# Down halves of one expert's run placed between the gate and up halves of the next

## What was changed

The experts are run in nine windows. The first has the 28 gate and up units of expert 0. The next seven, a loop, have the gate and up units of expert j and the down units of expert j-1, in each chunk in the order G0, G1, D0, U0, U1, D1. The last has the 14 down units of expert 7. The loads are issued in the same order. Number, size and buffering of the units and their matmuls are the same. Around them: the transposed products go to the two banks of PSUM that the up products use (2 and 3), the fold of a half-filled tile goes back into its own gate bank, and the four output banks hold the down sums through a whole window. Since `ea_hi` and `ea_lo` are in use by then, the output goes to a float32 tile `y` of its own and is scattered by float32 matmuls, four of them in class 0 and 1 and eight in class 2 and 3 (sixteen rounded ones before); the 0/1 matrix for it is kept in two copies. The gather for the next expert stands at the last two units of a window, with ScalarE emptying the bank of the high part and VectorE that of the low part (ScalarE both before). The diff, cut to its core:

```diff
-LEAD = 2
-GATHERS, GATHER_AT = 8, 4 * EC + 3
+GATHERS = 8
+UP = ("G0", "G1", "U0", "U1")
+DOWN = ("D0", "D1")
+FIRST = [(c, k) for c in range(EC) for k in UP]
+BODY = [(c, k) for c in range(EC) for k in ("G0", "G1", "D0", "U0", "U1", "D1")]
+TAIL = [(c, k) for c in range(EC) for k in DOWN]
+PICK_AT = 3
...
-            put_r = sb("put_r", [P, 2, T, P], F32R, moe)
+            put_a = sb("put_a", [P, 2, T, P], F32, moe)
+            put_b = sb("put_b", [P, 2, T, P], F32, moe)
+            y = sb("y", [P, 2, D], F32, moe)
...
-            def load_rest(j, e, u0, u1):
-                for u in range(u0, u1):
-                    load_half(gm(j, u), (G_MOE + u) % RAW, *expert_src(e, u % JOB))
-
-            with sp_.Fori(0, N_EXP - 1) as j:
-                load_rest(j, j, RAW, JOB)
-                load_rest(j, j + 1, JOB, JOB + RAW)
-            load_rest(N_EXP - 1, N_EXP - 1, RAW, JOB)
-            sp_.wait_ge(pe_half, gm(N_EXP - 1, JOB - 4))
...
+            def load_window(j, units):
+                for i, (c, k) in enumerate(units):
+                    e = j if k in UP else j - 1
+                    load_half(gm(j, units, i), at(units, i) % RAW, *expert_src(e, c, k))
+                    if units is FIRST and i == 0:
+                        sp_.wait_ge(S["od_lo"], T)
+                        sp_.dma_start(gain_row[:], w["od_norm_ffn"].broadcast_to([P, D])).then_inc(S["grow_in"], 16)
+                        sp_.dma_start(router[:],
+                                      w["od_router"][0].rearrange("(k p) e -> p k e", p=P)).then_inc(S["router_in"], 16)
+
+            load_window(0, FIRST)
+            with sp_.Fori(1, N_EXP) as j:
+                load_window(j, BODY)
+            load_window(N_EXP, TAIL)
...
+        def turned_chunk(units, i):
+
+            c, k = units[i]
+            if units is BODY:
+                return c if k == "D1" else None
+            if units is FIRST:
+                return c - 1 if k == "G0" and c else EC - 1 if i == len(FIRST) - 1 else None
+
+        def pick_turned(units, c, k):
+            return k == "G0" and c == (0 if units is FIRST else 2)
+
+        def pieces(units, i):
+
+            if units is FIRST and i == len(FIRST) - 1:
+                return range(4)
+            if units is BODY and i >= len(BODY) - 2:
+                return ((0,), (1, 2, 3))[i - len(BODY) + 2]
+            return ()
+
+        def each_window(eng, window):
+
+            window(0, FIRST)
+            with nc.Fori(1, N_EXP, engines=[eng.engine], hint_back_edge=True) as j:
+                window(j, BODY)
+            window(N_EXP, TAIL)
...
+            def outputs(down, g):
+
+                with act.If(down > 1):
+                    act.wait_ge(pe_half, g + 1)
                     for h in range(2):
...
+                        act.copy(y[:, 1, h * C:(h + 1) * C], ps[:, Y_BANK[1][h], :])
+                act.wait_ge(pe_half, g + 1)
+                for h in range(2):
+                    last = act.copy(y[:, 0, h * C:(h + 1) * C], ps[:, Y_BANK[0][h], :])
+                last.then_inc(S["y_ev"], 1)
...
+            def window(j, units):
                 act.activation(std[:, NORMS, 0:1], eps[:], ACT.Silu)
-                cls, whole = class_of(act, j), whole_of(act, j)
-                for u in range(JOB):
-                    step(j, u, cls, whole, last)
-
-            each_expert(act, expert)
+                if units is not TAIL:
+                    cls, whole = class_of(act, j), whole_of(act, j)
+                if units is not FIRST:
+                    down = class_of(act, j - 1)
+                for i, (c, k) in enumerate(units):
+                    g, n = gm(j, units, i), at(units, i + RING)
+                    if k == "G1":
+                        gate_out(j, c, cls, g)
+                    if units is not TAIL or i + RING < len(TAIL):
+                        hi(gm(j, units, i + RING), n % RAW, n % RING, 16 * (JOB // RAW) * j + 16 * (n // RAW + 1))
+                    if k == "U0":
+                        folded_out(j, c, cls, whole)
+                    if pick_turned(units, c, k):
+                        act.wait_ge(S["pt_mm"], j + 1)
+                        act.copy(put_b[:], ps[:, 3, :].rearrange("p (n t s) -> p n t s", n=2, t=T)).then_inc(S["pt_ev"], 1)
+                    if (units is BODY and (c, k) == (0, "U1")) or (units is TAIL and i == 0):
+                        act.wait_ge(S["sc_mm"], 4 * j)
+                        act.copy(put_a[:], put_b[:]).then_inc(S["put_mv"], 1)
+                    if len(pieces(units, i)):
+                        with unless_done(act, j):
+                            for p in pieces(units, i):
+                                gathered(j + 1, p)
+                    if turned_chunk(units, i) is not None:
+                        turned_high(j, turned_chunk(units, i), cls)
+                    if (c, k) == (EC - 1, "D1"):
+                        outputs(down, g)
+
+            each_window(act, window)
...
+            def gathered_low(e, p):
+                dve.wait_ge(S["ga_mm"], GATHERS * e + (2 * p + 2))
+                dve.tensor_copy(g_lo[:, 2 * p:2 * p + 2, :],
+                                ps[:, 1, :].rearrange("p (k s) -> p k s", k=2)).then_inc(S["ga_lo"], 1)
...
+            def window(j, units):
+                if units is not TAIL:
+                    cls = class_of(dve, j)
+                for i, (c, k) in enumerate(units):
+                    g, n = gm(j, units, i), at(units, i + RING)
+                    if k == "U1":
+                        product(j, c, cls, g)
+                    if units is TAIL and i == 0:
+                        add_outputs(j)
+                    if units is not TAIL or i + RING < len(TAIL):
+                        lo(gm(j, units, i + RING), n % RAW, n % RING)
+                    if units is BODY and (c, k) == (0, "G0"):
+                        add_outputs(j)
+                    if units is not TAIL and (c, k) == (PICK_AT, "G0"):
+                        with unless_done(dve, j):
+                            dve.wait_ge(S["pt_mm"], j + 1)
+                            make_pick(j + 1)
+                    if len(pieces(units, i)):
+                        with unless_done(dve, j):
+                            for p in pieces(units, i):
+                                gathered_low(j + 1, p)
+                    if turned_chunk(units, i) is not None:
+                        turned_low(j, turned_chunk(units, i), cls)
+
+            each_window(dve, window)
...
+            def gather(e, p, first):
+
+
+                for low in range(2):
+                    if p:
+                        pe.wait_ge(S[("ga_hi", "ga_lo")[low]], 4 * e + p)
+                    elif first is not None:
+                        pe.wait_ge(S["e_silu"], first)
...
-            def unit(j, u, cls):
-                g, r, s = gm(j, u), (G_MOE + u) % RING, (G_MOE + u) % RAW
-                if u < 4 * EC:
-                    c, up = u // 4, u // 2 % 2
-                    if u == 0:
-                        pe.wait_ge(S["ga_ev"], GATHERS * j + GATHERS)
-                    if u % 4 == 0 and c:
+            def up_unit(j, units, i, cls):
+                c, k = units[i]
+                g, n = gm(j, units, i), at(units, i)
+                up, k0 = UP.index(k) // 2, UP.index(k) % 2 * 4
+                if k == "G0":
+                    if c:
                         pe.wait_ge(S["e_silu"], 2 * EC * j + 2 * c)
-                    if u % 4 == 2 and c:
-                        pe.wait_ge(S["e_ufree"], EC * j + c)
-                    bh, bl = cols_view(whi[:, r, :], 4), cols_view(wlo[:, s, :], 4)
-
-                    def cells(t):
-                        rs = slice(t * P, (t + 1) * P)
-                        for k in range(4):
-                            kk = u % 2 * 4 + k
-                            yield (ps[:, 2 * up + t, :], g_hi[:, kk, rs], g_lo[:, kk, rs], bh[:, k, :], bl[:, k, :],
-                                   kk == 0, kk == KD - 1)
-                else:
-                    v = u - 4 * EC
-                    if v == 0:
-                        pe.wait_ge(S["e_silu"], 2 * EC * j + 2 * EC)
+                    else:
+                        pe.wait_ge(S["ga_hi"], 4 * j + 4)
+                        pe.wait_ge(S["ga_lo"], 4 * j + 4)
+                if k == "U0":
+                    if c or units is BODY:
+                        pe.wait_ge(S["e_lo"], EC * j + c)
+                    if pick_turned(units, c, "G0"):
                         pe.wait_ge(S["pt_ev"], j + 1)
-                    pe.wait_ge(S["e_lo"], EC * j + (max(v // 2 + 1, EC - 1) if v == 0 else v // 2 + 1))
-                    bh, bl = cols_view(whi[:, r, :], 2), cols_view(wlo[:, s, :], 2)
...
+            def down_unit(j, units, i, down):
+                c, k = units[i]
+                g, n, v = gm(j, units, i), at(units, i), 2 * c + DOWN.index(k)
+                if v == 0:
```

(173 more changed lines are left out.)

235 lines of the change are left out of this document (78 added, 157 removed).

## What the kernel has to compute

```python
def swiglu(h, w_gate, w_up, w_down):
    return (jax.nn.silu(h @ w_gate) * (h @ w_up)) @ w_down

def moe_swiglu(h, w_router, w_gate, w_up, w_down):
    b, s, d = h.shape
    t = h.reshape(b * s, d)
    logits = (t @ w_router).astype(jnp.float32)
    top_vals, top_idx = lax.top_k(logits, TOP_K)
    gates = jax.nn.softmax(top_vals, axis=-1)
    combine = jnp.sum(jax.nn.one_hot(top_idx, N_EXPERTS, dtype=jnp.float32) * gates[..., None], axis=1)
    combine = combine.astype(t.dtype)
    out = jnp.zeros_like(t)
    for e in range(N_EXPERTS):
        out = out + combine[:, e:e + 1] * swiglu(t, w_gate[e], w_up[e], w_down[e])
    return out.reshape(b, s, d)
```

## The kernel as it stood

| | |
|---|---|
| Time, median of three runs | 1682.28 us (1681.82 to 1685.48) |
| The profiled execution's own time | 1687.94 us, its span 1686.1 us |
| TensorE clock granted, mean | 0.97 |
| Busy: PE / PEld / DVE / ACT | 1586.0 (94%) / 1258.7 (75%) / 1180.9 (70%) / 1029.8 us (61%) |
| Read from HBM | 422.77 MB, 251 GB/s over the span |
| Chain that ended last | PE 76%, ACT 7%, issue 7%, DMA 5%, DVE 4% |

### Its profile

One profiled execution on the slowest core, in us unless ns is written; L12 is line 12 of the kernel. 1 busy time (PEld: TensorE's weight loads), 2 busy tenths in 40 slices (PEclk: granted clock), 3 DMA queues, 4 the chain that ended last, 5 costly groups with the idle time before them and its releaser, 6 DMA issues.

```text
span 1686.1 us, 21503 instructions
## 1 busy us (share of the span) xinstructions
PE 1586.0 (94%) x7183; PEld 1258.7 (75%) x7184; DVE 1180.9 (70%) x971; ACT 1029.8 (61%) x959; POOL 29.4 (2%) x35
## 2 busy tenths in 40 slices
PE   8988999999798999999999999999999999888986
PEld 6767888878477777887678888888888777667764
DVE  4634645457967998879985555455554699998888
ACT  5445534346546887768884444444444588888775
POOL 0000000003300000000000000000000000000000
PEclk9968999999798999999999999999999999999999
DMA  8502555546044999999996666565665799999995
GB/s 308 192 26 62 186 176 175 180 146 225 1 163 145 387 405 377 365 322 340 392 399 199 197 202 213 191 203 195 204 206 188 244 387 405 380 393 396 351 358 217
DMA packets 184408, 425.84 MB, mean 253 GB/s; under 512 B 8196, under 2 KB 11444, under 8 KB 184278
## 3 DMA queue, kind: packets, MB, share of 16 engines
q1 hardware_dynamic: 184278, 423.86, 70.9%
HBM read 422.77 MB, written 1.06 MB: 251 GB/s over the span
## 4 chain that ended last, share of the span: by engine, by line
PE 76%; ACT 7%; issue 7%; DMA 5%; DVE 4%; ACTq 1%; DVEq 1%; SPq 0%
PE ps L1618 14%; PE ps L1633 14%; PE ps L1621 7%; PE ps L1262 6%; PE ps L1260 6%; PE ps L1261 6%; PE ps L1624 5%; PE ps L1630 5%; DMA raw<-in_od_exp_down_dram 4%; ACT whi L483 4%; PE ps L1695 2%; PE ps L1302 1%; DVE wlo L781 1%; PE ps L1677 1%; DVE cv L1014 1%
## 5 line engine op out<-in xcount | busy, mean ns | idle before, releaser
L781 DVE TENSOR_TENSOR wlo<-raw,whi 128x2048 fp32r<-128x2048 f32 x399 | 909.9, 2291 | 385.9 <-ACT whi L483 382.7
L483 ACT CAST whi<-raw 128x2048 fp32r<-128x2048 f32 x399 | 762.1, 1912 | 440.5 <-PE ps L1633 241.7
L1618 PE MATMUL ps<-whi,g_hi 128*128 128x512 f32 x896 | 276.4, 431 | 21.9 <-ACT e_a L740 16.5
L1633 PE MATMUL ps<-wlo,g_hi 128*128 128x512 f32 x896 | 248.4, 399 | 7.9 <-issue 4.8
L1618 PEld LDWEIGHTS ps<-whi,g_hi 128*128 128x128 f32 x896 | 164.8, 191 | 86.0 <-issue 31.2
L1633 PEld LDWEIGHTS ps<-wlo,g_hi 128*128 128x128 f32 x896 | 170.2, 190 | 50.2 <-issue 5.0
L1618 PE MATMUL ps<-whi,ea_hi 128*128 128x512 f32 x448 | 124.8, 400 | 6.7 <-ACT e_a L740 6.1
L1633 PE MATMUL ps<-wlo,ea_hi 128*128 128x512 f32 x448 | 124.8, 400 | 4.1 <-DVE wlo L781 3.6
L1633 PEld LDWEIGHTS ps<-wlo,ea_hi 128*128 128x128 f32 x448 | 83.6, 189 | 29.4 <-DVE wlo L781 10.3
L1618 PEld LDWEIGHTS ps<-whi,ea_hi 128*128 128x128 f32 x448 | 79.9, 190 | 23.9 <-ACT whi L483 8.2
L1621 PE MATMUL ps<-whi,g_lo 128*128 128x512 f32 x336 | 92.9, 398 | 0.0
(11 more groups left out here) (303 smaller groups left out, 2058.8 us busy)
## 6 DMA issues: line engine op xcount, KB each, us to landing
raw<-in_od_exp_gate_dram SPq DMA_DIRECT2D x112, 1024.0 KB, 8.1
raw<-in_od_exp_up_dram SPq DMA_DIRECT2D x112, 1024.0 KB, 7.8
raw<-in_od_exp_down_dram SPq DMA_DIRECT2D x112, 1024.0 KB, 9.2
raw<-in_ev_w_in_dram SPq DMA_DIRECT2D x12, 1024.0 KB, 9.2
raw<-in_ev_ffn_gate_dram SPq DMA_DIRECT2D x11, 1024.0 KB, 5.1
raw<-in_ev_ffn_up_dram SPq DMA_DIRECT2D x11, 1024.0 KB, 5.1
raw<-in_ev_ffn_down_dram SPq DMA_DIRECT2D x11, 1024.0 KB, 4.9
raw<-in_od_w_in_dram SPq DMA_DIRECT2D x10, 1024.0 KB, 5.1
```

Of the source, the lines that this page charges most:

```text
L483: act.copy(whi[:, r, :], raw[:, s, :]).then_inc(hi_done, 1)
L781: dve.tensor_tensor(wlo[:, s, :], raw[:, s, :], whi[:, r, :].bitcast(F32), ALU.subtract).then_inc(lo_done, 1)
L1618: pe.matmul(dst, a_hi, b_hi, start=first, stop=False)
L1633: last = pe.matmul(dst, a_hi, b_lo, start=False, stop=final)
```

## A guess before measuring

TensorE was taken to bound the class 2 stretches and the DMA the class 0 ones. Gains of 13 + 11 + 8, less 10 for gather and scatter, plus 8 from seams, made 30 us less: 1652 us, range 1632 to 1674.

## Measured

New time over old: 1.0595, so slower.

The changed kernel takes 1783.45 us (1780.29 to 1785.76) against 1682.49 us, a ratio of 1.0595 with a 95% interval of 1.0574 to 1.0616: 101 us slower.

A forecast was written before the change was run, and what follows sets the result against it.

The forecast's parts named there:

- The bunched gather, with the scatter: At window ends: TensorE waits for each bank; about 4 us per class 2 window, under 1 in DMA-bound ones, some 10 at most.
- the DMA as the only bound of the class 0 stretches: Class 0 stretches: the DMA sets the pace at 389 GB/s, share 1.05, with VectorE close behind at 47.67 of 50 us.
- The gain of the mix: Light units beside TensorE-bound ones save 13 us in the fourth expert's window, 11 in the sixth's, about 8 around expert 1.
- near balance: Expert 1, class 1, 12 matmuls a unit: mixing with class 0 units can bring its stretches to 387 GB/s, about 8 us.
- Another 8 us from light windows: What is left of the seams in the light windows, spread more evenly, may give a few more; 8 us in the sum.
- The strongest way to the other side: Each chunk's U0 waits for copies in shared banks, 1 us in 56 chunks: over 50 us, about 1700 us; slower given 0.09.
- The float32 scatter: In the windows, counted with the bunched gather as a cost, the two together some 10 us at most.

## Review

### Why the prediction was wrong

The forecast was 1652 us, 30 us less, in a range of 1632 to 1674; the kernel took 1783.45 us, 101 us more than 1682.49.

**The main cause is the passages from one window to the next, for which the forecast had some 10 us in all.** (The nine windows are numbered 0 to 8.) They cost 20 us each beyond the units in them, 140 us in seven; by the same reckoning, an estimate, the passages from expert to expert of the kernel before cost some 45 us, so that the change added about 95. Two things make most of that. The gather for the next expert uses the two gate banks, which come free only in the last chunk of a window, so its 48 matmuls of 0.12 us each stand close together, 12 ahead of the window's last unit and 36 behind it; they pass two banks to and fro with ScalarE and VectorE, and the casts of units soon stop. And TensorE's loop turns back right behind it, with one microsecond of work queued, so that the wait at the turn lies bare: 4.6 to 6.1 us at each of six turns, and then the first unit at half the clock. With the gathers left out, the changed kernel took 1713.09 us (72 us less), with TensorE's loop written out 1748.4 us (37 us less), with both 1701.29 us against 1681.25 us of the kernel before beside it (80 us less). The same two edits on the kernel before gave 14 and 6 us. So about 60 of the 101 us (80 less 20) belong to the new place of these two; the 20 is a sum of two runs, as the two edits together were not run on the kernel before, and the number is uncertain by some 10 us.

Point by point:

- *The bunched gather, with the scatter, at about 4 us in each of the three windows with class 2 work and less than 1 us in the DMA-bound ones* was the step that failed. The forecast took the DMA as the only bound of the class 0 stretches, so that a standstill of the others would be made up from the buffers. With the gathers left out, the passage from window 6 to 7, class 0 on both sides, took 25.0 instead of 34.7 us, and all seven 72 us less. The rows already warned of it: VectorE was busy 47.67 of 50 us in a class 0 stretch. With three `whi` buffers there is no store of cast units, so while TensorE gathers and waits, the casts stop (18 us between the starts of two casts of ScalarE at that passage), the seven raw buffers fill, and the DMA falls to 4 GB/s. Little of this is caught up: the chunks of windows 6 and 7 took 16.2 us each, where the four gate and up units of before (10.6 and 11.6 us) with two down units at 2.6 us make 15.8 and 16.8. The sum was off in itself, too: three times 4 us and four times up to 1 us make 12 to 16 us, not "some 10 us at most".
- *The turn of the loop* had no term at all. In the kernel before, the turn stood behind down units: it shows as 1.3 us of idle time behind three class 0 units, and as nothing over 0.4 us behind one class 1 and two class 2 units; 4.77 us more stand where the loop is left for the last expert. That trace could hint at it, and the hint was not looked for. At each of the six turns of the changed kernel two instruction transfers, 0.03 MB together, start within the gap or up to 1.4 us ahead of it, which fits a wait for instructions but does not prove it. The Trainium skill, "Advanced Engine Details and Errata", section "ISA Cache", gives 16 KB as the size of a line of instructions; the two transfers of 0.03 MB agree with that size.
- *The gain of the mix*: forecast 13 + 11 + 8 = 32 us, found about 15, by estimate. In window 3, the fourth expert's, a chunk with two light down units took 24.9 us where four class 2 units and two light ones had taken 21.0 + 2 x 2.6 = 26.2: 9 us in seven chunks. In window 5, the sixth's, it took 19.1 where 10.5 + 2 x 4.7 = 19.9 had been: 6 us. For these two the mechanism was right and the size two thirds and half of the forecast. In window 1, of class 1, the gain was missing: 17.0 against 11.9 + 2 x 2.6 = 17.1. The forecast called that expert near balance at 0.22 us a matmul; its 12 matmuls a unit start 0.233 us apart (0.93 us for four), and TensorE had no gap there in the kernel before. With light units at 8 x 0.233 = 1.87 us it could by estimate have run at 11.9 + 2 x 1.87 = 15.6 us a chunk. But each chunk's transposes now wait about 0.9 us for VectorE's product, 5.6 us in the six chunks between the window's first product and last, where the kernel before waited for nothing. The rest of the distance stays open.
- *Another 8 us from light windows whose passages would be spread more evenly* did not come; the passages are where the time went.
- *The strongest way to the other side*, that transposes and up products share two banks and each chunk's third unit waits for the copies, giving 1700 us, named the side but not the cause. In the middle windows this wait is rare: between a window's first product and its last TensorE waited for these copies once in each of windows 1, 2, 5 and 7 (0.8 to 1.9 us) and not at all in 3, 4 and 6. It holds in the first window, where no down unit stands between: a chunk took 12.3 us, before 10.3 us, and with the transposes back in banks 4 and 5 it took 10.9 us and the kernel 6 us less, a difference not clear of noise.
- *The float32 scatter* was feared in the same 10 us; with it narrowed to 64 of 512 columns the kernel took 1781.43 us, which is no change.

The clock follows the gaps. At the passage from window 6 to 7 it was granted at 0.56 in 4 us of the 5.89 us gap and at 0.58 in the next four, near the lower of its two levels (1.2 and 2.4 GHz), after TensorE had stood still, and four matmuls took 1.71 us in place of 1.09. The Trainium skill, "TensorE: Matmul & The Clock Gate", section "What's actually happening", calls the low clock the state of rest that activity lifts, and the trace agrees.

What stays open: the other 41 us, and the 15 us that the mix gave back, make 56 us to be found beyond gather and turn. The first window holds about 12 (six chunks, 2.0 us longer each), and the stretch from the last product to the end 12 (56.8 us against 45.0). Some 30 us are left in the passages: with both edits the seven still hold some 50 us more than their units (the kernel before, less the 20 us of its two edits, some 25), in register loads, the handing over of outputs, the wait for VectorE's adds and the half clock. No run separates these.

### What to carry to other kernels

When two stages are interleaved, look first at what loses its old cover: work that was spread between units and must now go to the one place where its buffers are free. Price that place as a standstill of every engine that shares a short ring of buffers with it, and ask of a stretch "bound by the DMA" whether a second engine is nearly as busy (here VectorE, 47.67 of 50 us), since then little is caught up. A loop's turn should stand where its engine has work queued: here 1 us of it was too little, and behind the down units of class 1 and 2 the turn did not show.

### What the runs showed of the hardware

- TensorE's wait at the turn of a loop of 42 units was 4.6 to 6.1 us when 1 us of matmuls was queued behind the last wait. With the loop written out it was 1.4 to 2.2 us at five of the six places and gone at one. Before the change, the turn showed as 1.3 us behind a down unit of 8 matmuls (1.9 us), three times, and not over 0.4 us behind units of 12 and 20 matmuls (2.8 and 4.7 us), three times; leaving the loop cost one gap of 4.77 us.
- Two edits that each remove a gap do not add: 37 and 72 us gave 80. With the gathers alone gone, the six gaps at the turn had already fallen from 4.6 to 6.1 us down to 1.4 in one and 3.0 to 3.8 us in the others.
- A scatter of 3.6 us of matmuls, cut to an eighth of its columns and 1.0 us, changed nothing that can be told: VectorE's adds, which stand behind a unit's 2.29 us, set the time, and TensorE's wait for them grew from 1.83 to 4.38 us.
